# List of expert passes made ahead of the gates, and low parts of the first expert bias made on GpSimd

**Profiler page.** One profiled execution on the slowest core, in us unless ns is written; L12 is line 12 of the kernel. 1 busy time (PEld: TensorE's weight loads), 2 busy tenths in 40 slices (PEclk: granted clock), 3 DMA queues, 4 the chain that ended last, 5 costly groups with the idle time before them and its releaser, 6 DMA issues.

```text
span 1693.2 us, 23235 instructions
## 1 busy us (share of the span) xinstructions
PE 1651.0 (98%) x8693; PEld 950.6 (56%) x8694; DVE 747.0 (44%) x1140; ACT 513.0 (30%) x753; POOL 24.0 (1%) x56
## 2 busy tenths in 40 slices
PE   7999999999999999999999999999999999999998
PEld 6767433333333433333433333358888787788886
DVE  3658532323232323232322223256666655866665
ACT  3555112121221212121212121234334544553333
POOL 1001000000000000000000000001000000000000
PEclk9999999999999999999999999999999999999999
DMA  9889796999999999999999999977555643555551
GB/s 344 319 316 370 329 427 261 417 427 427 428 427 428 426 427 429 378 428 428 428 427 428 428 427 428 428 295 260 190 182 199 196 153 125 174 175 179 194 194 53
DMA packets 118145, 550.23 MB, mean 325 GB/s; under 512 B 7200, under 2 KB 67680, under 8 KB 88144
## 3 DMA queue, kind: packets, MB, share of 16 engines
q1 hardware_dynamic: 115584, 540.63, 80.3%
q0 software_dynamic: 2448, 8.89, 1.6%
q10 hardware_dynamic: 64, 0.02, 0.0%
HBM read 548.46 MB, written 1.05 MB: 325 GB/s over the span
## 4 chain that ended last, share of the span: by engine, by line
PE 83%; DMA 8%; DVE 6%; ACT 1%; issue 1%; DVEq 0%; ACTq 0%; SPq 0%
PE PS L1115 25%; PE PS L1102 13%; PE PS L1218 9%; PE PS L720 8%; PE PS L1248 7%; DMA ring<-in_w_mlp 6%; PE PS L1221 5%; PE PS L1076 3%; PE PS L757 2%; PE PS L1096 2%; PE PS L1067 2%; PE PS L1085 1%; PE PS L1109 1%; DMA ring<-in_w_in 1%; DVE w_lo L2258 1%
## 5 line engine op out<-in xcount | busy, mean ns | idle before, releaser
L1115 PE MATMUL PS<-ring,scr 128*64 128x512 f32 x1632 | 375.6, 614 | 4.3 <-DMA ring<-in_w_mlp 4.2
L1115 PEld LDWEIGHTS PS<-ring,scr 128*64 128x64 f32 x1632 | 112.9, 135 | 251.6 <-issue 240.5
L1701 ACT ACTIVATE w_hi<-ring 128x2048 fp32r<-128x2048 f32 x90 | 172.5, 1916 | 232.8 <-PE PS L1221 129.4
L2258 DVE TENSOR_TENSOR w_lo<-ring,w_hi 128x2048 fp32r<-128x2048 f32 x90 | 206.0, 2289 | 79.2 <-ACT w_hi L1701 79.1
L1102 PE MATMUL PS<-ring,scr 128*64 128x512 f32 x800 | 182.7, 599 | 0.0
L1643 ACT ACTIVATE scr<-scr 64x512 f32<-64x512 f32 x68 | 42.5, 625 | 411.3 <-DVE scr L2229 411.3
L2229 DVE TENSOR_SCALAR scr<-PS 64x512 f32<-64x512 f32 x68 | 46.4, 682 | 264.9 <-PE PS L1115 260.6
L2239 DVE SCALAR_TENSOR_TENSOR ys_both<-PS,scr,ys_both 128x512 fp32r<-128x512 f32 x34 | 25.5, 751 | 310.5 <-ACT ys_both L1660 310.5
L1218 PE MATMUL PS<-HT_both,w_hi 128*128 128x512 f32 x640 | 159.9, 392 | 0.0
L1218 PEld LDWEIGHTS PS<-HT_both,w_hi 128*128 128x128 f32 x640 | 116.2, 189 | 21.6
L1102 PEld LDWEIGHTS PS<-ring,scr 128*64 128x64 f32 x800 | 53.0, 136 | 95.0 <-issue 94.6
(11 more groups left out here) (383 smaller groups left out, 2109.3 us busy)
## 6 DMA issues: line engine op xcount, KB each, us to landing
ring<-in_w_mlp SPq DMA_DIRECT2D x144, 2048.0 KB, 20.3
mod<-in_w_mlp SPq DMA_DIRECT2D x24, 2048.0 KB, 21.0
ring<-in_w_ada SPq DMA_DIRECT2D x24, 1024.0 KB, 8.0
HT<-in_w_mlp SPq DMA_DIRECT2D x24, 1024.0 KB, 17.6
gains<-in_w_mlp SPq DMA_DIRECT2D x24, 1024.0 KB, 19.6
ring<-in_ffn_w_gate SPq DMA_DIRECT2D x22, 1024.0 KB, 5.3
ring<-in_ffn_w_up SPq DMA_DIRECT2D x22, 1024.0 KB, 5.3
ring<-in_ffn_w_down SPq DMA_DIRECT2D x22, 1024.0 KB, 4.8
```

Of the source, the lines that this page charges most:

```text
L1115: mm = pe.matmul(PS[c * CAP:(c + 1) * CAP, 4 + h, :], xsT[:, 2 * (j % 2) + k, j // 2, :], w[2 * k + h][:, c, :], start=False, stop=(j == 3 ...
L1701: act.activation(w_hi[:, at % PAIRS, :], raw(n), ACT.Copy).then_inc(hi_ready, 1)
L2258: dve.tensor_tensor(w_lo[:, at % PAIRS, :], raw(n), w_hi[:, at % PAIRS, :].bitcast(F32), ALU.subtract).then_inc(lo_ready, 1)
```

**Old kernel.**

| what | before |
|---|---|
| time, median of 3 runs (lowest to highest) | 1694.88 us (1693.76 to 1696.56) |
| profiled execution, its own time | 1694.91 us |
| its span | 1693.2 us |
| TensorE busy | 1651.0 us (98%) |
| VectorE / ScalarE / GpSimd busy | 747.0 / 513.0 / 24.0 us |
| TensorE's wait for `eh` (L2210) at the gather, once | 1.9 us |
| granted TensorE clock, 177 to 192 us / 192 to 199 us / 199 to 208.5 us | 1.00 / 0.76 / 1.00 |
| DMA in the same three windows | 149 / 425 / 436 GB/s |
| DMA from 254 to 296 us | 258 GB/s |
| DMA queue's wait for the list (L486) | 18.6 us |
| ScalarE writes the high parts of the bias (L1619), two instructions | 2.28 us from 166.69 us |
| GpSimd clears `ys_both` (L623) | 0.95 us at 162.92 us |

**Computes.**

```python
def moe_ffn(h, w_router, b_router, w_mlp1, b_mlp1, w_mlp2, b_mlp2):
    logits = (h @ w_router) + b_router
    top_v, top_i = lax.top_k(logits, TOP_K)          # 4 of 32 experts
    gates = jax.nn.softmax(top_v, axis=-1)
    ...                                              # tokens are sorted by expert, in blocks
    def expert_block(args):
        xb, e = args
        u = xb @ w_mlp1[e] + b_mlp1[e]               # 1024 -> 2048
        x_glu = jnp.minimum(u[..., ::2], SWIGLU_LIMIT)
        x_lin = jnp.clip(u[..., 1::2], -SWIGLU_LIMIT, SWIGLU_LIMIT)
        a = x_glu * jax.nn.sigmoid(SWIGLU_ALPHA * x_glu) * (x_lin + 1)
        return a @ w_mlp2[e] + b_mlp2[e]             # 1024 -> 1024
    ...                                              # weighted by the gates, summed by token
```

**Change tried.** The subtraction that makes the low parts of the first bias moves from VectorE to GpSimd, between its two clears; the second clear now comes after it. On VectorE the gates (reciprocal, scaling and the sums into `G`) move from ahead of the list to behind it, with a semaphore of their own, `gates_set`; VectorE waits for it ahead of its loop of passes, and TensorE waits for it where the gates are turned after the last pass. The list's semaphore now counts to 1.

```diff
--- before.py
+++ after.py
@@ -266,7 +266,7 @@
         landed = [sem(f"landed{s}") for s in range(SLOTS)]
         weights_used = sem("weights_used")
         moe_used = sem("moe_used")
-        cleared, gates_ps, gates_sb = sem("cleared"), sem("gates_ps"), sem("gates_sb")
+        gates_set, cleared, gates_ps, gates_sb = sem("gates_set"), sem("cleared"), sem("gates_ps"), sem("gates_sb")
         load_x, load_c, load_small = sem("load_x"), sem("load_c"), sem("load_small")
         load_gains2 = sem("load_gains2")
         load_bada2, load_gains1, load_gains3 = sem("load_bada2"), sem("load_gains1"), sem("load_gains3")
@@ -619,6 +619,15 @@
                 pool.dma_start(b2[g * E:(g + 1) * E, :],
                                a["b_mlp2"][0][:, (g % 2) * HALF:(g % 2 + 1) * HALF]).then_inc(load_moe, 16)
             pool.memset(placesT[:].rearrange("p a b -> p (a b)").bitcast(U32), 0).then_inc(cleared, 1)
+            pool.wait_ge(cleared, 1)
+            for c in range(2):
+                pool.wait_ge(bias_hi, c + 1)
+                rows = slice(c * CAP + E, (c + 1) * CAP)
+                low_rows = b1s[rows].rearrange("p h f -> p (h f)")
+                pool.tensor_tensor(low_rows, b1[rows].rearrange("p (f c) -> p c f", c=2)[:, c, :], low_rows.bitcast(F32),
+                                   ALU.subtract).then_inc(bias_lo, 1)
+                pool.wait_ge(bias_lo, c + 1)
+            pool.wait_ge(bias_lo, 2)
             pool.wait_ge(sq_ready, TT + 4 * TT)
             pool.memset(ys_both[:].rearrange("p a b -> p (a b)").bitcast(U32), 0).then_inc(cleared, 1)
             pool.wait_ge(row_ps, 2)
@@ -1048,6 +1057,7 @@
 
             def turn_gates():
 
+                pe.wait_ge(gates_set, 1)
                 for g in range(4):
                     mm = pe.matmul(PS[g * E:(g + 1) * E, 5, 0:P], G[:, g // 2, :], ident[:], start=True, stop=True)
                 mm.then_inc(gates_ps, 1)
@@ -2162,25 +2172,7 @@
             for t in range(TT):
                 dve.tensor_scalar(sel[:, t, :], iota[:, 0:CAP], rk[:, t, 0:1], None, ALU.is_equal)
             dve.tensor_scalar(eh[:], halves, row_of[:, 0:1], None, ALU.mult).then_inc(main.sel, 1)
-            for c in range(2):
-                dve.wait_ge(bias_hi, c + 1)
-                rows = slice(c * CAP + E, (c + 1) * CAP)
-                low_rows = b1s[rows].rearrange("p h f -> p (h f)")
-                dve.tensor_tensor(low_rows, b1[rows].rearrange("p (f c) -> p c f", c=2)[:, c, :], low_rows.bitcast(F32),
-                                  ALU.subtract).then_inc(bias_lo, 1)
             dve.sem_inc(main.ysl, 1)
-            dve.wait_ge(r_act, 1)
-            link(dve.reciprocal(ssum[:, 4:6], ssum[:, 2:4]))
-            for t in range(TT):
-                ins = dve.tensor_scalar(gat[:, t, 0:TOPK], gat[:, t, 0:TOPK], ssum[:, 4 + t:5 + t], None, ALU.mult)
-            link(ins)
-            for k in range(TOPK):
-                for t in range(TT):
-                    ins = dve.scalar_tensor_tensor(out=G[:, t, :], in0=oh[:, t, k, :], scalar=gat[:, t, k:k + 1],
-                                                   in1=G[:, t, :], op0=ALU.mult, op1=ALU.add)
-                if k < TOPK - 1:
-                    link(ins)
-            ins.then_inc(r_dve, 1)
             dve.wait_ge(r_pe, 2)
             link(dve.tensor_copy(cnt, PS[0:1, 6, 0:E]))
 
@@ -2202,6 +2194,19 @@
             dve.tensor_copy(listi[:, PASSES_OF:2 * E], nb)
             dve.tensor_copy(listi[:, OF_PASS:TOTAL], listf[:, 0:2, :].rearrange("p a b -> p (a b)")).then_inc(r_dve, 1)
 
+
+            dve.wait_ge(r_act, 1)
+            link(dve.reciprocal(ssum[:, 4:6], ssum[:, 2:4]))
+            for t in range(TT):
+                ins = dve.tensor_scalar(gat[:, t, 0:TOPK], gat[:, t, 0:TOPK], ssum[:, 4 + t:5 + t], None, ALU.mult)
+            link(ins)
+            for k in range(TOPK):
+                for t in range(TT):
+                    ins = dve.scalar_tensor_tensor(out=G[:, t, :], in0=oh[:, t, k, :], scalar=gat[:, t, k:k + 1],
+                                                   in1=G[:, t, :], op0=ALU.mult, op1=ALU.add)
+                if k < TOPK - 1:
+                    link(ins)
+            ins.then_inc(gates_set, 1)
 
             def select(e, places):
 
@@ -2239,6 +2244,7 @@
                 dve.scalar_tensor_tensor(out=ys_both[:, 1, :], in0=PS[:, 6, :], scalar=gate_of_place,
                                          in1=ys_both[:, 0, :].bitcast(F32), op0=ALU.mult, op1=ALU.subtract).then_inc(s.ysl, 1)
 
+            dve.wait_ge(gates_set, 1)
             dve.wait_ge(r_dve, R_LIST)
 
             def listed(i, last):
@@ -2492,7 +2498,7 @@
 GLA_A = (0, 1)
 G_QK, G_K2, G_AT, G_ST, G_VAR, G_OG, G_GATED = 2, 4, 5, 6, 7, 8, 9
 A_K2T, A_MIXT = 5, 9
-R_G, R_LIST = 1, 2
+R_LIST = 1
 M2_LN, M2_GM, M2_BR = 2, 3, 4
 RING_2 = 2
 M2_WST, M2_GMT = 3, 5
```

**Outcome.** The edit hardly moved the run time (+0.21%).

| what | before | after |
|---|---|---|
| time, median of 13 runs each (lowest to highest) | 1694.64 us (1693.67 to 1699.72) | 1698.29 us (1697.42 to 1700.87) |
| ratio to before, 95% interval | | 1.0021 [1.0013, 1.0028] |
| profiled execution, its own time / span | 1694.91 / 1693.2 us | 1698.07 / 1696.3 us |
| TensorE / VectorE / GpSimd busy | 1651.0 / 747.0 / 24.0 us | 1654.4 / 746.9 / 28.9 us |

The second product of the first pass now starts at 202.05 us, against 198.75: 3.30 us later. From there the passes run as before (the second product of the second pass starts at 229.61 us against 226.31, again 3.30 us later), and the span is 3.1 us longer. The loss lies before that point.

The account below looks back on a forecast made before the run. TensorE sets the end, waiting once for VectorE in the first expert pass; the second product comes 2.47 us earlier, or about 3.1 if the clock holds. Expected saving 2.8 us, so 1692.1 us, between 1690.4 and 1694.3.

Parts of the forecast that it names:

- The step that failed: Before the first product: GpSimd's subtractions begin near 168, TensorE needs them at 175.60, so each may take over 3 us.
- VectorE's first pass: VectorE's first instruction of the pass moves from 192.50 to about 190.0 us, with 2.47 us of bias subtraction taken off.
- the list, forecast 4.8 us earlier: With the gates moved behind it, the list is ready about 4.8 us earlier, freeing ScalarE and the DMA queue sooner.
- The later wait: After the first product (191.78), TensorE's 1.93 us wait for the next selection goes; at most 3.56 of 6.97 us gained.
- the forecast's better case: First pass, clock holding: second product about 3.1 us earlier, 3.41 us after 191.78 plus about 0.45 us of wait.
- The clock: After the first pass's wait: lower clock is part of the 3.56 us; gain 2.47 at slow pace, about 3.1 otherwise.
- The order of list and gates: On VectorE before its first pass: gates are only moved, and the pass still comes after them; earlier DMA earns nothing.
- The named way to slower: A 7 us GpSimd subtraction: first product 7.3 us later, second about 3.9, time 1698.8 us; slower had chance 0.06.

**Why the prediction was wrong.**

The forecast was 1692.1 us, between 1690.4 and 1694.3, a gain of 2.8 us. The measured time was 1698.29 us, 0.21% slower than before.

**The main cause.** GpSimd's subtractions (2.40 and 2.54 us) and its clear (0.95 us) run beside VectorE's last small instructions ahead of TensorE's first gather of tokens, and hold some of these up until they end: a cast of 0.17 us lasts 1.22, a `tensor_scalar` of 0.20 us lasts 1.07. The gather starts 2.42 us later. The waits that this gives TensorE, 1.07 and 1.68 us, are followed by a granted clock of 0.51, at which the stretch to the first product takes 9.52 us instead of 5.34. With GpSimd's part alone the kernel took 1698.74 us; with the order of list and gates alone 1694.18 us, against 1694.25 for the kernel before, timed beside both; with the whole change and 11 filler matmuls that keep TensorE busy through its waits 1693.83 us, 0.29% under the change. In the profile, up to the second product of the first pass, 2.42 us of the loss are the hold-up and 4.44 us the clock (4.18 ahead of the first product, 0.26 in it), and 3.56 us come back because a later wait of TensorE, and the slow clock behind that, are gone. The sum is 3.30 us.

**The step that failed** is the one that let GpSimd run for nothing as long as it ended before 175.60 us, when TensorE needs the low parts. It did end in time: the low parts were ready at 172.97, the clear at 174.02. The step priced GpSimd only by its own finish and left VectorE's instructions beside it at their durations of the kernel before, and so the gather at its start of 171.81 us. It came at 174.23. The Trainium skill, "SBUF — State Buffer", section "Who interferes with whom", says that a VectorE instruction in a two-port mode, which casts and `tensor_scalar` can enter, and a GpSimd instruction exclude one another for a whole instruction. The trace agrees for these two: the cast ended 0.03 us after GpSimd's first subtraction, the `tensor_scalar` 0.05 us after the second.

**VectorE's first pass.** It was forecast at about 190.0 us, from 192.50 less the 2.47 us of subtraction taken off VectorE. It came at 192.25: nearly all that was spared went into the hold-up, 2.41 us by the time VectorE's part for the gather was ready. For the same reason the list, forecast 4.8 us earlier, was ready only 2.5 us earlier (185.75 against 188.24). With GpSimd made to start only after VectorE's part for the gather, the gather stayed at 171.90 us, but the list was held up by 4.03 us instead and the pass came at 193.97; that kernel took 1695.15 us, ratio 1.0005 [0.9996, 1.0014]. At both places tried, the work cost VectorE about as much beside GpSimd as in its own queue, or more.

**The later wait.** It was forecast that TensorE's wait of 1.93 us for the selection of the next pass would go, and that the stretch from the end of the first product to the second would fall from 6.97 us towards 3.41. Both happened, but by luck: the first product ended 6.9 us later, and VectorE was hardly earlier. The size of this term was read about rightly: with the filler of the right size the stretch took 3.81 us (193.66 to 197.47), where the forecast's better case had 3.86 (3.41 and 0.45 of wait). But the gather was still 2.0 us later than before, so the second product started only 1.28 us earlier, at 197.47 us against 198.75. That kernel took 1693.83 us against 1695.05 for the kernel before, a ratio of 0.9992 [0.9983, 1.0001], which is not told apart from no gain.

**The clock.** The forecast read the lower clock in the kernel before, behind its wait of 1.93 us, as something that might be won back, worth about 0.6 us (3.1 us of gain against 2.47). That a new wait could set it off ahead of the first product was put at nothing; at 4.2 us it is the largest term of the loss.

**The order of list and gates** was said to bring nothing of its own, as VectorE's pass comes behind both. That held: the order alone measured a ratio of 0.9998 [0.9989, 1.0007].

**The named way to slower** was a GpSimd that takes 7 us for a subtraction and delays TensorE directly. Its time, 1698.8 us, is near the measured one by chance, as its cause is not what happened: the subtractions took 2.40 and 2.54 us, and TensorE did not wait for GpSimd.

**What to carry to other kernels.**

Work moved to an idle GpSimd is not free while VectorE runs beside it: list which VectorE instructions fall into its interval. Here casts and `tensor_scalar` instructions over many columns, and, beside a subtraction that reads SBUF, instructions with two SBUF inputs lasted at least until the GpSimd instruction under way ended; count such instructions so. Price a new wait of TensorE by the clock behind it too; here waits of 1.07 and 1.68 us were followed by 4.2 us of loss. Filler matmuls fitted to the waits took that away (1693.83 us), while 25 of them, longer than the waits, delayed the gather by another 2 us and left the kernel at 1695.69 us.

**What was not expected of the hardware.**

- Not every VectorE instruction is held. Beside GpSimd's subtractions a reduction (0.37 us), an instruction with one input in PSUM and one in SBUF (0.23 us) and a `tensor_scalar` of one element per partition (0.15 us) kept their times; so did a comparison with two SBUF inputs (0.29 us) that started 0.02 us ahead of the second subtraction. With the subtractions put later, a scan and a product with two SBUF inputs, started beside one of them, were held for 1.80 and 2.23 us.
- GpSimd's clear held a pair of `tensor_scalar` instructions with one input (1.05 us for a pair that takes 0.42), but in the kernel before, the same clear ran from 162.92 to 163.87 us beside a product with two SBUF inputs that took its usual 0.68 us. The Trainium skill, "SBUF — State Buffer", section "Who interferes with whom", says that an instruction with two SBUF inputs contends with a GpSimd instruction that reads SBUF, and not with one that only writes it. The product beside the clear, and the product held beside a subtraction, agree with this.
- The length of a wait alone did not decide the clock. In the kernel before, the granted clock was 0.75 from 191.80 to 198.75 us, where a wait of 1.93 us falls; with the order of list and gates alone it was 1.00 from 191.80 to 199.00, where one of 1.91 us falls, and with GpSimd's subtractions put later 1.00 from 193.30 to 199.60, where one of 1.87 us falls. Executions of one and the same kernel differ too: in 53 of the kernel before, the mean granted clock lay between 0.997 and 1.000. With VectorE held up ahead of the gather and no added filler the clock fell each time: in the profiles of the change, of GpSimd's part alone and of the subtractions in pieces it was 0.51, 0.50 and 0.55 from the gather to the first product. What decides it after a single wait stays open.
